# First attention: units by pairs of heads, two logits products issued together

## The chip, the cores and the metric

The kernel runs on one core of one Trainium2 chip. The metric is the device time of one execution in microseconds (us); several runs are timed, and their median is given.

## The reference

The program is two transformer blocks in float32 on one sequence of 512 positions with 1,024 features. The first block mixes by a sparse attention and a gated linear attention and ends in a mixture of 32 experts; the second has two more attentions and 64 experts. The change is in the first block's sparse attention. What it computes, with 8 heads of 64 features and 128 kept keys for each query (cut):

```python
def dsa_attention(q, k, v, iq, ik, iw, rel_bias):
    topk = min(INDEX_TOPK, s_len // 4)
    ...
        score = jnp.where(causal[None], score, -jnp.inf)
        _, idx = lax.top_k(score, topk)
        ...
        logits = jnp.einsum('bqhd,bqkhd->bhqk', qb, k_sel).astype(jnp.float32) * A_HEAD_DIM ** -0.5
        logits = logits + jnp.transpose(bias, (0, 3, 1, 2)).astype(jnp.float32)
        logits = jnp.where(valid[:, None], logits, -jnp.inf)
        p = jax.nn.softmax(logits, axis=-1).astype(v.dtype)
        return jnp.einsum('bhqk,bqkhd->bqhd', p, v_sel)
```

## The kernel before

The program is a row of thirteen stages, each a block in which the five engines run their own lists of instructions and wait for one another by semaphores; the next stage begins when all engines have ended the block. The stage of this case, `attn1`, is the function `attention` (L903), called by `first_attention` (L1024). Two later stages, `mla` and `fox`, call the same function with other arguments.

The stage works in 32 units. A unit is one head h and one block t of 128 queries (t from 0 to 3), and it covers the 128 x (t + 1) keys that those queries may see. The kernel does not gather the kept keys: an earlier stage has left a mask `keep` that holds a large negative number where a key is not kept, and the softmax runs over all keys up to the block. Before, the units are ordered head by head, with t running inside: sizes 128, 256, 384, 512, then the next head's 128.

Each unit passes through these steps:

- POOL adds the head's row of position biases to the mask (L1018) and puts the sum into one of six buffers. After each fourth unit it also does a piece of the gating of the linear attention (`gate_rows`, L1034 and L1037), which has nothing to do with the unit.
- TensorE makes the logits (L935) into bank i % 3 of PSUM. The queries and keys of a head have 64 features, and two heads lie above each other: the even one in partitions 0 to 63, the odd one in partitions 64 to 127 (`pair`, in `first_attention`). In float32 a product runs as two passes, each with its own load of weights, so the trace has two records for one product.
- VectorE adds the mask to the logits and takes the row maximum in one instruction (L991, two records), which is the reading of the logits that the semaphore `scored` counts; then it negates the maximum (L994).
- ScalarE takes the exponential and its row sum (L973) into one of four `probs` buffers.
- TensorE turns the probabilities, one 128 x 128 transpose for each block of keys (L944), into bank 3 + u % 2, and ScalarE copies the result to SBUF (L967), counted by `turned`.
- TensorE multiplies by the values (L954), t + 1 accumulating products of 64 columns, into bank 5 + u % 2.
- VectorE takes the reciprocal of the row sum (L999) and normalises the result into its place (L1001), counted by `normed`.

TensorE's list is a software pipeline written out by hand. In its turn i it issues the logits of unit i, the turns of unit i - 3 and the values of unit i - 5. VectorE's list has in its turn i the reading of unit i, then the normalisation of unit i - 5. ScalarE's has the copy of unit i - 3, then the exponential of unit i. The waits that matter here: logits i wait until unit i - 3 has been read (their bank is free); turns u wait for the exponential of u and the copy of u - 2; values u wait for the copy of u and the normalisation of u - 2. Ahead of its list TensorE runs four products that nobody reads (L928).

The indexer of the stage `mix` is used by the prediction as a row to compare with: its score products (L488, input `heads`, 32 features for each head) take four heads from four quarters of the partitions, one after another.

Of the kernel before, what the change touches and what calls it, by code (L numbers as in the profile page):

```python
# [21 lines left out]
P = 128  # L22
S = 512
T = S // P
# [8 lines left out]
HEADS = 8  # L33
# [176 lines left out]
def row_blocks(I, name, c0, n):  # L210

    return I[name][0].rearrange("(p c) n -> p c n", p=P)[:, :, c0:c0 + n]
# [21 lines left out]
def product(K, mm):  # L234

    mm.then_inc(K.products, 1)
    K.n_products += 1
    return K.n_products
# [7 lines left out]
def chunked(slot, chunks, width):  # L246
    return slot[:, 0:chunks * width].rearrange("p (c n) -> p c n", c=chunks)
# [652 lines left out]

def attention(K, tag, dim, out_col, bias=None, keep=None, loads=(), heads=None, rest=None):  # L903

    nc = K.nc
    s = K.sem
    maxed, expd, turned = s(f"{tag}_max_ready"), s(f"{tag}_probs_ready"), s(f"{tag}_turned_copied")  # L910
    scored, normed = s(f"{tag}_logits_read"), s(f"{tag}_out_normed")
    query, key = heads or (lambda h: K.qt[0:dim, h, :], lambda h: K.kt[0:dim, h, :])
    z = K.scr[:, 3072:4608].rearrange("p (b s) -> p b s", b=3)
    RING = 6
    offsets = K.scr[:, 0:512 * RING].rearrange("p (b s) -> p b s", b=RING)
    offset_ready = s(f"{tag}_offsets_ready")
    probs = K.scr[:, 8192:10240].rearrange("p (b s) -> p b s", b=4)
    turn = K.scr[:, 4608:6144].rearrange("p (b s) -> p b s", b=3)
    mx, neg, rsum, rinv = (K.small[:, 576 + 32 * n:608 + 32 * n] for n in range(4))
    units = [(h, t) for h in range(HEADS) for t in range(T)]  # L920
    N = len(units)
    at_s, at_t, at_o = [], [], []
    with nc.Block(no_gpsimd_drain=True) as block:
        @block.tensor
        def _(pe):

            for _ in range(WARM_UP):
                pe.matmul(K.bank[7][:, :], K.ident[:, :], K.causal[:, :], start=True, stop=True)  # L928
            for i in range(N + 5):
                if i < N:  # L930
                    h, t = units[i]
                    n = P * (t + 1)
                    if i >= 3:
                        pe.wait_ge(scored, i - 2)
                    at_s.append(product(K, pe.matmul(K.bank[i % 3][:, 0:n], query(h)[:, P * t:P * t + P],  # L935
                                                     key(h)[:, 0:n], start=True, stop=True)))
                if 3 <= i < N + 3:
                    u = i - 3
                    h, t = units[u]
                    pe.wait_ge(expd, u + 1)  # L940
                    if u >= 2:
                        pe.wait_ge(turned, u - 1)
                    for k in range(t + 1):
                        mm = pe.transpose(K.bank[3 + u % 2][:, P * k:P * k + P], probs[:, u % 4, P * k:P * k + P],  # L944
                                          K.ident[:, :])
                    at_t.append(product(K, mm))
                if i >= 5:
                    u = i - 5
                    h, t = units[u]
                    pe.wait_ge(turned, u + 1)  # L950
                    if u >= 2:
                        pe.wait_ge(normed, u - 1)
                    for k in range(t + 1):
                        mm = pe.matmul(K.bank[5 + u % 2][:, 0:64], turn[:, u % 3, P * k:P * k + P],  # L954
                                       K.v[:, k, 64 * h:64 * h + 64], start=k == 0, stop=k == t)
                    at_o.append(product(K, mm))

        @block.scalar
        def _(act):
            for i in range(N + 3):  # L960
                if i >= 3:
                    u = i - 3
                    n = P * (units[u][1] + 1)
                    act.wait_ge(K.products, at_t[u])
                    if u >= 3:
                        act.wait_ge(K.products, at_o[u - 3])
                    act.activation(turn[:, u % 3, 0:n], K.bank[3 + u % 2][:, 0:n], ACT.Copy).then_inc(turned, 1)  # L967
                if i < N:
                    n = P * (units[i][1] + 1)
                    act.wait_ge(maxed, i + 1)  # L970
                    if i >= 4:
                        act.wait_ge(K.products, at_t[i - 4])
                    act.activation(probs[:, i % 4, 0:n], z[:, i % 3, 0:n], ACT.Exp, bias=neg[:, i:i + 1],  # L973
                                   accum_out=rsum[:, i:i + 1]).then_inc(expd, 1)

        @block.vector
        def _(dve):
            step = K.dve.on(dve)
            for i in range(N + 5):
                if i < N:  # L980
                    h, t = units[i]
                    n = P * (t + 1)
                    dve.wait_ge(K.products, at_s[i])
                    if i >= 3:
                        dve.wait_ge(expd, i - 2)
                    zi, logits = z[:, i % 3, 0:n], K.bank[i % 3][:, 0:n]
                    mask = K.causal[:, S - n:S]
                    if bias is not None:
                        dve.wait_ge(offset_ready, i + 1)
                        mask = offsets[:, i % RING, 0:n]  # L990
                    dve.tensor_tensor_reduce(zi, logits, mask, 1.0, float(MASKED) * 2, ALU.add, ALU.max,  # L991
                                             mx[:, i:i + 1]).then_inc(scored, 1)
                    dve.wait_ge(scored, i + 1)
                    dve.tensor_scalar(neg[:, i:i + 1], mx[:, i:i + 1], -1.0, None, ALU.mult).then_inc(maxed, 1)  # L994
                if i >= 5:
                    u = i - 5
                    h, t = units[u]
                    dve.wait_ge(expd, u + 1)
                    step(dve.reciprocal(rinv[:, u:u + 1], rsum[:, u:u + 1]))  # L999
                    dve.wait_ge(K.products, at_o[u])  # L1000
                    dve.tensor_scalar(K.hr[:, t, out_col + 64 * h:out_col + 64 * h + 64], K.bank[5 + u % 2][:, 0:64],  # L1001
                                      rinv[:, u:u + 1], None, ALU.mult).then_inc(normed, 1)

        @block.sync
        def _(sp):
            for place, src, arrived in loads:
                sp.dma_start(place, src).then_inc(arrived, 16)

        @block.gpsimd
        def _(pool):  # L1010
            if bias is None:
                return
            pool.wait_ge(K.bias_in, 32)
            for i, (h, t) in enumerate(units):
                n = P * (t + 1)
                if i >= RING:
                    pool.wait_ge(scored, i - RING + 1)
                pool.tensor_tensor(offsets[:, i % RING, 0:n], bias(h)[:, S - n:S], keep[:, t, 0:n],  # L1018
                                   ALU.add).then_inc(offset_ready, 1)
                if rest and i % 4 == 3:  # L1020
                    rest(pool, i // 4)


def first_attention(K):  # L1024
    K.router_in, K.router_loads = K.sem("router1_weights_arrived"), 2
    K.router_w = chunked(K.small[:, 1408:1408 + 36 * KC], KC, 36)
    bias_rows = [a.rearrange("p (h s) -> p h s", h=4) for a in (K.junk.rearrange("p b d -> p (b d)"), K.spare[:, :])]

    def gate_rows(pool, part):
        step = K.pool.on(pool)  # L1030
        t, second = divmod(part, 2)
        o = K.hr[:, t, 512:1024]
        if second:
            step(pool.tensor_tensor(o, o, K.rg[:, t, :], ALU.mult))  # L1034
        else:
            o = o.rearrange("p (h v) -> p h v", h=4)
            step(pool.tensor_tensor(o, o, K.gla_rs[:, 4 * t:4 * t + 4].unsqueeze(2).broadcast_to([P, 4, P]), ALU.mult))  # L1037

    pair = lambda a: lambda h: a[64 * (h % 2):64 * (h % 2) + 64, h // 2, :]
    attention(K, "attn1", 64, 0, bias=lambda h: bias_rows[h // 4][:, h % 4, :], keep=K.keep, rest=gate_rows,  # L1040
              heads=(pair(K.q_pairs), pair(K.k_pairs)),
              loads=[(K.router_w[:, :, 0:4], row_blocks(K.I, "w_router_group", 0, 4), K.router_in),
                     (K.router_w[:, :, 4:36], row_blocks(K.I, "w_router_expert", 0, 32), K.router_in)])
# [1508 lines left out]
```

## Time and profile before

| | |
|---|---|
| Median of 3 runs | 2139.01 us (2130.59, 2139.01, 2141.0) |
| The profiled execution, its own time | 2131.11 us |
| Its span, first to last instruction | 2129.4 us |
| Mean granted clock of TensorE | 0.943 of full speed |
| First logits to last output of the changed stage | 352.5 to 405.3 us from the span's start |

In the trace PE is TensorE's matmul, PEld its load of weights, DVE VectorE, ACT ScalarE, POOL GpSimd and SP SyncE. Times in the timeline are counted from the span's start. A record of TensorE ends where the profiler models its end, some 0.2 us after the next product may start, so the distance from start to start tells more than the length of a record. The name after a tile's `<-` is what is read; tiles that lie in the large buffers are called `big`, `heads` and `small`.

### The profile page before, as it was taken

Reading aid. Unit: us, or ns where it says so; the run is one execution under the profiler, and the core shown is the slowest. Engines: PE = TensorE matmul, PEld = TensorE weight load, DVE = VectorE, ACT = ScalarE, POOL = GpSimd, SP = SyncE. Lnnn points to the kernel's source line nnn. Section 1 sums busy time; section 2 is a strip of 40 time slices with the busy share of each in tenths; the row PEclk is TensorE's granted clock in tenths of the full one; section 3 lists DMA queues with packets and bytes.
Section 4 is the critical chain, followed back from the end, with each engine's and each line's share of the span. In section 5 each row is a group of like instructions: output and inputs, shape, how many; then the busy total and the mean of one; then the engine's idle time right before and its main releaser. Section 6 shows DMA issues by size and latency. Waiting matters only on the chain. (4 is left out here: it accounts for less than half of the span.)

```text
span 2129.4 us, 27141 instructions
## 1 busy us (share of the span) xinstructions
PE 1938.6 (91%) x8322; PEld 1324.2 (62%) x8322; DVE 1204.0 (57%) x2222; ACT 952.8 (45%) x1620; POOL 586.8 (28%) x435
## 2 busy tenths in 40 slices
PE   7989988998999997689998989989999999999992
PEld 3534434685777675367876877557766666666661
DVE  1654403536777774246164335467777777776763
ACT  2411213524656553356264323256655555555551
POOL 4799995201222222000000000022222222222211
PEclk9698989988999999799999999999999999999996
DMA  5353332263999993211202235459999999999973
GB/s 179 117 169 137 119 119 82 77 243 126 326 334 333 327 325 121 91 50 41 80 6 79 85 114 198 158 187 343 338 340 323 330 337 329 329 326 325 318 256 100
DMA packets 120531, 437.46 MB, mean 205 GB/s; under 512 B 31920, under 2 KB 36416, under 8 KB 83328
## 3 DMA queue, kind: packets, MB, share of 16 engines
q1 hardware_dynamic: 92760, 402.69, 51.1%
q0 software_dynamic: 27648, 33.67, 7.1%
q8 instruction: 46, 0.75, 0.1%
q14 instruction: 37, 0.30, 0.0%
q10 hardware_dynamic: 40, 0.05, 0.0%
HBM read 442.51 MB, written 63.48 MB: 238 GB/s over the span
## 5 line engine op out<-in xcount | busy, mean ns | idle before, releaser
L1620 DVE TENSOR_TENSOR big_parts<-big,h_cols_parts 128x1024 fp32r<-128x1024 f32 x384 | 460.3, 1223 | 136.7 <-ACT h_cols_parts L1673 126.0
L1673 ACT ACTIVATE h_cols_parts<-big 128x1024 fp32r<-128x1024 f32 x384 | 395.1, 1056 | 103.9 <-PE bank L1579 56.0
L1610 PE MATMUL bank<-big,heads 128*128 128x512 f32 x768 | 352.7, 602 | 1.5 <-ACT heads L1681 1.5
L1577 PE MATMUL bank<-h_cols_parts,heads_parts 128*128 128x512 f32 x768 | 310.5, 404 | 20.3 <-DVE heads_parts L1641 20.0
L1884 POOL DMA_INDIRECT acc_scratch<-heads,small x96 | 159.0, 1656 | 615.6 <-DVE small L1651 374.8
L1579 PE MATMUL bank<-h_cols_parts,heads_parts 128*128 128x512 f32 x768 | 301.7, 393 | 0.0
L1578 PE MATMUL bank<-big_parts,heads_parts 128*128 128x512 f32 x768 | 300.8, 392 | 0.0
L1610 PEld LDWEIGHTS bank<-big,heads 128*128 128x128 f32 x768 | 138.3, 190 | 139.8 <-issue 137.8
L1706 ACT ACTIVATE heads<-bank 128x512 f32<-128x512 f32 x96 | 57.4, 598 | 324.7 <-DMA acc_scratch<-heads,small 247.7
L1711 POOL MEMSET heads<- 128x2048 f32 x2 | 3.6, 1806 | 645.4 <-POOLq L1192 645.4
L1577 PEld LDWEIGHTS bank<-h_cols_parts,heads_parts 128*128 128x128 f32 x768 | 145.8, 190 | 53.0 <-DVE heads_parts L1641 13.0
L488 PE MATMUL bank<-big,h_cols 128*128 128x512 f32 (+1 forms) x384 | 167.8, 593 | 0.0
L1579 PEld LDWEIGHTS bank<-h_cols_parts,heads_parts 128*128 128x128 f32 x768 | 145.2, 189 | 31.7
L1578 PEld LDWEIGHTS bank<-big_parts,heads_parts 128*128 128x128 f32 x768 | 145.5, 189 | 27.6
L1723 POOL DMA_INDIRECT heads<-h_scratch,small x96 | 112.6, 1173 | 169.1 <-DVE small L1651 148.3
L488 PEld LDWEIGHTS bank<-big,h_cols 128*128 128x128 f32 x384 | 75.7, 218 | 89.8 <-issue 89.2
L1641 DVE TENSOR_TENSOR heads_parts<-bank,heads_parts 128x512 fp32r<-128x512 f32 x192 | 123.2, 684 | 3.5 <-ACT heads_parts L1699 3.5
L1102 PE MATMUL bank<-big_parts,heads_parts 128*128 128x512 f32 x288 | 115.5, 401 | 0.0
L1590 PEld LDWEIGHTS bank<-ident,heads 128*128 128x128 f32 x768 | 98.4, 191 | 23.5 <-DMA heads<-h_scratch,small 15.4
L1590 PE MATMUL bank<-ident,heads 128*128 128x128 f32 x768 | 102.8, 277 | 8.0 <-DMA heads<-h_scratch,small 7.1
L1699 ACT ACTIVATE heads_parts<-bank 128x512 fp32r<-128x512 f32 x192 | 103.3, 594 | 9.9 <-PE bank L1590 9.9
L1649 DVE TENSOR_SCALAR small<-bank 128x1 int32<-128x1 f32 x96 | 21.2, 220 | 128.5 <-DMA acc_scratch<-heads,small 127.1
(387 smaller groups left out, 3040.8 us busy)
## 6 DMA issues: line engine op xcount, KB each, us to landing
big<-in_w_exp_down_dram SPq DMA_DIRECT2D x96, 1024.0 KB
big<-in_w_exp_gate_dram SPq DMA_DIRECT2D x96, 1024.0 KB
big<-in_w_exp_up_dram SPq DMA_DIRECT2D x96, 1024.0 KB
big<-in_w_in_dram SPq DMA_DIRECT2D x13, 2048.0 KB, 8.8
junk<-in_w_mod_dram SPq DMA_DIRECT2D x12, 1024.0 KB, 5.1
spare<-in_w_mod_dram SPq DMA_DIRECT2D x12, 1024.0 KB, 5.2
big<-in_w_out_dram SPq DMA_DIRECT2D x4, 2048.0 KB, 10.4
h_scratch<-h_rows SPq DMA_DIRECT2D x8, 512.0 KB, 2.6
```

The source lines that it names most:

```text
L488: mm = pe.matmul(out, lhsT, rhs, start=c == 0, stop=c == len(lhs_rhs) - 1)
L1102: pe.matmul(banks[t][:, :], a_high, low, start=False, stop=False)
L1577: pe.matmul(b_au[b][:, :], x_high, gu_high[:, :, c, :], start=c == 0, stop=False)
L1578: pe.matmul(b_au[b][:, :], x_high, gu_low[q][:, :, c, :], start=False, stop=False)
L1579: mm = pe.matmul(b_au[b][:, :], x_low, gu_high[:, :, c, :], start=False, stop=c == KC - 1)
L1590: mm = pe.transpose(b_xt[half][:, P * k:P * k + P], xg[:, b, 4 * half + k::KC], K.ident[:, :])
L1610: mm = pe.matmul(b_y[half][:, :], hidt[:, b, P * j:P * j + P], dn[q][:, j, 512 * half:512 * half + 512], start=j == 0, stop=j == FH - 1)
L1620: dve.tensor_tensor(gu_low[q][:, :, part, :], gu[q][:, :, part, :], gu_high[:, :, part, :].bitcast(F32), ALU.subtract).then_inc(w_low, 1)
L1641: dve.tensor_tensor(xt_low[:, b, part], b_xt[half][:, :], xt_high[:, b, part].bitcast(F32), ALU.subtract).then_inc(xt_low_ready, 1)
L1673: act.activation(gu_high[:, :, part, :], gu[q][:, :, part, :], ACT.Copy).then_inc(w_high, 1)
L1723: pool.indirect_dma_start(out=xg[:, b, :], out_offset=None, in_=K.h_dram, in_offset=bass.IndirectOffsetOnAxis(idx[:, q:q + 1], 0), bounds_ ...
L1884: return pool.indirect_dma_start(out=K.acc_dram, out_offset=bass.IndirectOffsetOnAxis(at, 0), in_=rows, in_offset=None, bounds_check=S - 1 ...
```

## The change

`attention` gets an argument `pairs`, 1 where it isn't given and 2 in the first attention. It sets the order of the units: with 2, the heads are taken two by two, and for each block t the even head's unit is followed by the odd head's. So sizes run 128, 128, 256, 256, 384, 384, 512, 512. All engines follow this order. TensorE's list is issued in steps of `pairs` turns: with 2 it has the logits of units i and i + 1, then turns i - 3, values i - 5, turns i - 2, values i - 4. With 1 the order of the instructions is the old one. The bodies of the three parts, their waits and their buffers stay as they were.

```diff
-    units = [(h, t) for h in range(HEADS) for t in range(T)]
+    units = [(h + odd, t) for h in range(0, HEADS, pairs) for t in range(T) for odd in range(pairs)]
...
-            for i in range(N + 5):
-                if i < N:
...
+            def logits(i):
+                if not 0 <= i < N:
+                    return
+                h, t = units[i]
+                n = P * (t + 1)
+                if i >= 3:
+                    pe.wait_ge(scored, i - 2)
+                at_s.append(product(K, pe.matmul(K.bank[i % 3][:, 0:n], query(h)[:, P * t:P * t + P],
+                                                 key(h)[:, 0:n], start=True, stop=True)))
+
+            def turns(u):
...
+                pe.wait_ge(expd, u + 1)
+                if u >= 2:
+                    pe.wait_ge(turned, u - 1)
...
+            def values(u):
...
+                pe.wait_ge(turned, u + 1)
+                if u >= 2:
+                    pe.wait_ge(normed, u - 1)
...
+            for i in range(0, N + 6, pairs):
+                for odd in range(pairs):
+                    logits(i + odd)
+                for odd in range(pairs):
+                    turns(i - 3 + odd)
+                    values(i - 5 + odd)
...
-    attention(K, "attn1", 64, 0, bias=lambda h: bias_rows[h // 4][:, h % 4, :], keep=K.keep, rest=gate_rows,
+    attention(K, "attn1", 64, 0, bias=lambda h: bias_rows[h // 4][:, h % 4, :], keep=K.keep, rest=gate_rows, pairs=2,
```

## Rows read from the trace of the kernel before

**Rows 1.** The page, busy time, share of the span and instructions.
```profile
PE 1938.6 (91%) x8322; PEld 1324.2 (62%) x8322; DVE 1204.0 (57%) x2222; ACT 952.8 (45%) x1620; POOL 586.8 (28%) x435
```
**Rows 2.** Sums over the stage: busy (instructions) per engine, granted clock, DMA share, GB/s.
```profile
352.40:405.40 53.00, 52.48 (x305) 36.84 (x304) 32.25 (x160) 31.71 (x96) 30.58 (x33) 1.00 0.00 1
```
**Rows 3.** Groups by line in the same stretch: busy, mean ns | idle before, releaser.
```profile
L935 PE MATMUL bank<-heads 64*128 64x128 f32 (+3 forms) x64 | 24.9, 477 | 0.0
L954 PE MATMUL bank<-heads,big 128*128 128x64 f32 x160 | 21.2, 265 | 0.0
...
L991 DVE CUSTOM_DVE_ANT_0 big<-bank,big 128x128 f32<-128x128 f32 (+3 forms) x32 | 15.7, 491 | 18.0 <-PE bank L935 16.8 <-ACT big L973 1.0
L944 PE MATMUL bank<-ident,big 128*128 128x128 f32 x80 | 15.6, 293 | 0.0
```
**Rows 4.** TensorE's timeline over one head: start, us, line, count.
```profile
374.20 0.49 PE L935 MATMUL bank<-heads 64*128 64x128 f32 x2
374.62 0.44 PE L944 MATMUL bank<-ident,big 128*128 128x128 f32 x2
...
378.92 1.12 PE L935 MATMUL bank<-heads 64*128 64x512 f32 x2
379.97 0.33 PE L944 MATMUL bank<-ident,big 128*128 128x128 f32 x1
...
380.85 0.48 PE L935 MATMUL bank<-heads 64*128 64x128 f32 x2
```
**Rows 5.** The same timeline at the stage's end and the next stage's start.
```profile
402.70 2.17 PE L954 MATMUL bank<-heads,big 128*128 128x64 f32 x18
...
405.67 3.77 PE L1144 MATMUL bank<-ident,h_rows 128*128 128x128 f32 x32 [0.79 <-PEq L923]
```
**Rows 6.** The same timeline at the stage's start.
```profile
352.49 2.42 PE L935 MATMUL bank<-heads 64*128 64x128 f32 x8
354.85 0.33 PE L944 MATMUL bank<-ident,big 128*128 128x128 f32 x1
```
**Rows 7.** TensorE's timeline at the indexer's scores, in two short windows.
```profile
63.74 0.80 PE L488 MATMUL bank<-heads 32*128 32x256 f32 x3
...
64.33 0.64 PE L488 MATMUL bank<-heads 32*128 32x256 f32 x3
64.58 1.06 PE L488 MATMUL bank<-small,gain 16*128 16x512 f32 x1
```
**Rows 8.** Weight loads of the four products ahead of the stage, one each pass.
```profile
347.76 0.33 PEld L928 LDWEIGHTS bank<-causal,ident 128*128 128x128 f32 x1 [0.52 <-issue]
348.62 0.33 PEld L928 LDWEIGHTS bank<-causal,ident 128*128 128x128 f32 x1 [0.52 <-issue]
```
**Rows 9.** VectorE's timeline: the first reading, and one 512-column unit.
```profile
353.01 0.29 DVE L991 CUSTOM_DVE_ANT_0 big<-bank,big 128x128 f32<-128x128 f32 x1 [7.68 <-PE bank L935]
...
366.78 0.69 DVE L991 CUSTOM_DVE_ANT_0 big<-bank,big 128x512 f32<-128x512 f32 x1 [0.70 <-PE bank L935]
...
367.78 0.28 DVE L1001 TENSOR_SCALAR h_rows<-bank,small 128x64 f32<-128x64 f32 x1
368.08 0.29 DVE L991 CUSTOM_DVE_ANT_0 big<-bank,big 128x128 f32<-128x128 f32 x1
```
**Rows 10.** POOL by line: count, duration ns min/median/max, first and last start.
```profile
L1018 POOL TENSOR_TENSOR big<-junk,keep_mask x16: 452/858/1268, 345.9 to 363.8; 128x128 f32<-128x128 f32 x4, 128x256 f32<-128x256 f32 x4, 128x384 f32<-128x384 f32 x4, 128x512 f32<-128x512 f32 x4
...
L1034 POOL TENSOR_TENSOR h_rows<-h_rows,big x4: 1260/1264/1273, 355.6 to 391.6; 128x512 f32<-128x512 f32 x4
...
L1037 POOL TENSOR_TENSOR h_rows<-h_rows,small x4: 1037/1043/1052, 349.2 to 384.9; 128x512 f32<-128x512 f32 x4
```
**Rows 11.** Sums before and during the indexer's scores, columns as in rows 2.
```profile
55.00:62.00 7.00, 7.00 (x34) 6.97 (x34) 0.00 (x0) 0.39 (x3) 6.55 (x6) 0.50 0.15 58
62.00:82.00 20.00, 20.00 (x54) 10.28 (x54) 13.30 (x19) 10.82 (x24) 11.89 (x9) 0.50 0.60 211
```
**Rows 12.** TensorE's timeline before the scores.
```profile
57.73 4.20 PE L488 MATMUL bank<-big,h_cols 128*128 128x8 f32 x19
```

More of the change, by code:

```diff
@@ L898, with attention @@
 EXP_LIMIT = 80.0
-def attention(K, tag, dim, out_col, bias=None, keep=None, loads=(), heads=None, rest=None):
+def attention(K, tag, dim, out_col, bias=None, keep=None, loads=(), heads=None, rest=None, pairs=1):
     nc = K.nc
@@ L928, in _ @@
                 pe.matmul(K.bank[7][:, :], K.ident[:, :], K.causal[:, :], start=True, stop=True)
-            for i in range(N + 5):
-                if i < N:
[L931 to L956, printed above, removed]
@@ new lines, in logits @@
+            def logits(i):
[8 more added lines that the diff above has]
+            def turns(u):
+                if not 0 <= u < N:
+                    return
+                h, t = units[u]
+                pe.wait_ge(expd, u + 1)
+                if u >= 2:
+                    pe.wait_ge(turned, u - 1)
+                for k in range(t + 1):
+                    mm = pe.transpose(K.bank[3 + u % 2][:, P * k:P * k + P], probs[:, u % 4, P * k:P * k + P],
+                                      K.ident[:, :])
+                at_t.append(product(K, mm))
@@ new lines, in values @@
+            def values(u):
+                if not 0 <= u < N:
+                    return
+                h, t = units[u]
+                pe.wait_ge(turned, u + 1)
+                if u >= 2:
+                    pe.wait_ge(normed, u - 1)
+                for k in range(t + 1):
+                    mm = pe.matmul(K.bank[5 + u % 2][:, 0:64], turn[:, u % 3, P * k:P * k + P],
+                                   K.v[:, k, 64 * h:64 * h + 64], start=k == 0, stop=k == t)
+                at_o.append(product(K, mm))
```

## The prediction

> **What bounds the kernel now.** I read the page's table of engines first. TensorE is busy for 91% of the span, no other engine above 57% [rows 1]; but that is a mean over thirteen stages, so the second view is the sum over the first attention alone, from its first logits to its last output. There TensorE is busy 52.48 of 53.00 us at full granted clock, VectorE 32.25, ScalarE 31.71, POOL 30.58, and the DMA engines move nothing [rows 2]. So in this stage the order and cost of what TensorE runs set the time, and nothing is being loaded that a shorter stage could collide with. The next stage starts when the stage's last block ends (its first product waited for that, [rows 5]), so what the stage loses the kernel loses.
>
> The third view groups TensorE's work by line: the logits products cost most (64 records, two passes for each of 32), then the values products (160), then the turns (80) [rows 3]. The fourth is TensorE's timeline over one head. Two logits of the same block 6.65 us apart (374.20 and 380.85) are the period of four units [rows 4]. I split it:
> - A logits product of 128 columns lasts 0.42 us up to the turn behind it (374.20 to 374.62), one of 512 columns 1.05 (378.92 to 379.97). 384 more columns in two passes cost 0.63, so 0.82 to 0.83 ns per column and pass, 2.13 us for the 1,280 columns of a head's four products.
> - Values: 18 passes in 2.17 us, a record being 0.27 long, are 0.11 each. Turns: 32 in 3.77 us, also 0.11 [rows 5]. A head has 20 and 10: 3.3 us.
> - Left over: 6.65 - 2.13 - 3.3 = 1.2 us, 0.30 for each of the four visits that TensorE pays to a logits product between turns and values. The reader sees half of it in the 128-column product: 0.42 us for 0.21 of columns [rows 4].
>
> That the 0.30 belongs to the visit and not to the product is seen at the stage's start, where four logits products run back to back: 2.36 us up to the first turn (352.49 to 354.85) for 2.13 us of columns, so one extra of 0.2, not four [rows 6].
>
> **The change, part by part.** *Fewer visits.* Today the first head's four products are one visit and the other 28 are alone: 29. Afterwards the first four still stand together (two pairs with no turn between) and 14 pairs follow: 15. 14 x 0.30 = 4.2 us less.
>
> *Two products at once.* The even head of a pair lies in partitions 0 to 63, the odd one in 64 to 127, and the banks i % 3 of two neighbours differ. No pair of 64-row logits is in this trace. The nearest rows are the indexer's scores, products of 32 rows whose heads lie in different quarters: three first passes of 256 columns stand within 0.80 us, their three second passes start together at 64.33 [rows 7]. The stage ran at half clock, where 512 columns take 0.86 us (347.76 to 348.62, [rows 8]), so six passes of 256 one after another would need 2.57 us; here they take 1.23, from 63.74 to 64.33 + 0.64. The bounds are nothing (they run one after another) and half of all the columns' time: 8 heads x 2.13 / 2 = 8.5 us. I take 8.5, since the nearest rows show full overlap.
>
> *What is added.* The second product's wait now stands ahead of two turns and two values products on TensorE's queue; it asks for the reading of the logits three units before. If it is late, those four are late, then ScalarE's copies and VectorE's normalisations. At the start it is late once: the fourth product asks for the first reading, which starts at 353.01 and takes 0.29 [rows 9], so it begins at about 353.4 where the third ends at 353.25, and with its own load and columns turns come about 0.7 us later than unhindered. Later on, a period of eight units is 2 x 3.3 + 2.13 + 4 x 0.30 = 9.9 us of TensorE where it was 13.3. VectorE needs for a 512-column unit 1.30 us from reading to next reading (366.78 to 368.08, [rows 9]); with the mean reading of 0.49 in place of 0.69 [rows 3] that is 1.10 per unit, 8.8 of 9.9. That is cover, but thin: the reading of a pair's second half stands behind a normalisation that waits for a values product. Going once through eight units with these durations, counted from the visit to the pair of 128 columns: the 512-column pair is ready at 8.9 us, its first half is read by 9.7, a normalisation follows, the second half is read from 10.2 to 11.0, and the next normalisation ends at 11.5, while the next pair's logits have been ready since 10.5. So VectorE is 0.9 us behind there, and recovers over the next two units. The wait that comes nearest is that of a values product at 11.7 for the normalisation that ended at 11.5: 0.2 us to spare. The logits' own waits have 0.3 us or more. For sixteen steps with such margins I give back 0.8 us (bounds: nothing, and one 512-column unit of VectorE, 1.30, for each of 15 steps, 19.5).
>
> *What is moved at no cost.* POOL makes the masks in the new order, alternating heads, with the same durations: 32 masks at a mean of 0.86 and the gating pieces at 4 x 1.26 and 4 x 1.04 are 36.7 us [rows 10]. It starts at 345.9, 6.6 us before the first logits [rows 6, 10], and the stage will still take some 41 us, so it stays ahead; without that lead it would be the second bound, 9.2 us per eight units. No DMA moves: the queue of SP has two router loads at the stage's start, unchanged. The two later attention stages call the function with pairs of one, and get the same order of instructions: nothing.
>
> The sum: -4.2 - 8.5 + 0.7 + 0.8 = **-11.2 us**. The profiled execution took 2131.1 us for a span of 2129.4, so it would be 2119.9. The runs shown have a median of 2139.0 (2130.6 to 2141.0), 7.9 above the profiled one; the time to forecast is that of such runs, 2139.0 - 11.2 = **2127.8**.
>
> **The rivals.** *A, the forecast*: full overlap, TensorE sets the pace. Its own range is 9.5 to 12.7 us less (two stalls doubled, or none), 2118.4 from the profiled time to 2129.5 from the median.
>
> *B, starts in order.* The second product's first pass can start only when the first product's second pass does: three passes' time instead of two, 4.3 us instead of 8.5, in all -7.0: 2132.0. Against it: the scores' first passes begin at 63.74, before the second pass of an earlier product at 64.58, and the three second passes stand behind the three first ones [rows 7]. The Trainium skill (TensorE: Matmul & The Clock Gate, section The mechanism) states that matmuls start and end strictly in program order. By that rule B is right; the trace disagrees at 63.74 and 64.58.
>
> *C, no overlap*: only the visits go. -4.2 + 0.7 = -3.5: 2135.5. Nothing in the trace speaks for it but that these are 64 rows by 128 columns, which never ran side by side here.
>
> *D, VectorE takes over as the bound.* If half of 15 steps' possible 1.30 us is waited for, 9.8 us come back: -12.7 + 0.7 + 9.8 = -2.2: 2136.8. For it: 8.8 us of work in a period of 9.9, in fixed order. Against: all waits that I followed had come in time. The Trainium skill (TensorEngine Tiling (Array Packing), section PSUM Bottleneck) warns that packing speeds up TensorE and leaves the emptying of PSUM as it was; no run here has shown that yet.
>
> *E, the clock: slower.* TensorE's granted clock was 0.50 during the scores, narrow products side by side, for 20 us without rising [rows 11]. If the paired logits let it fall in the attention, the 41 us left would double: -11.2 + 41 = +30, 2169. It decides against the change when more than 22 us of the stage run at half clock, and by over 0.5% above 44. Against: the clock had fallen before the scores, during products of 8 columns [rows 11, 12], and the attention of today with its 64-row and 64-column products holds 1.00 throughout [rows 2].
>
> **How the numbers follow.** Chances: A 0.64, B 0.12, C 0.08, D 0.11, E 0.05. The likeliest gives 2128. A measurement of this kernel can tell about 0.5% from no change, 10.7 us, and the runs shown differ by as much as that (10.4 us). A lies just beyond the line, so I give it 0.6 to be seen as faster; B 0.25 with its 7.0 us, C and D 0.1. Faster: 0.38 + 0.03 + 0.02 = 0.43. Slower: most of E and a little of D, 0.05. Within 0.5%: the rest, 0.52. The range goes from A's best in the lower frame, with 1 us for the half-clock stretch behind the stage (it may grow or shrink as the stage ends elsewhere), 2117, to D and C in the upper frame, 2138; E and the ends of the scatter are left out.
>
> **What would show it.** In the trace after: both logits of a pair start within hundredths of a microsecond and the turn follows about as soon as it did after one (A); the odd one's first pass with the even one's second (B); one behind the other (C). The eight-unit period should be 10 us, the stage's end near 394 instead of 405.3, TensorE's idle time in it under 2 us; more of it, ended by VectorE, is D. A granted clock below 1.00 there is E. I am wrong if the period stays above 11, or if the stage ends near 394 and a later stage gives the time back.

## The result, and the profile after

The changed kernel took 2116.15 us (median of 6 runs, 2111.14 to 2120.58) where the kernel before, run beside it, took 2136.53 (6 runs, 2130.59 to 2141.0): ratio 0.9904, 95% interval 0.9881 to 0.9927, 20.4 us faster. Forecast were 2127.8 us and 11.2 us less. The direction is right, the size is not, and the time lies 0.8 us below the range.

The profiled execution took 2116.95 us for a span of 2115.2. The page's table of engines and, below it, the sum over the stage from its first logits to its last output, and three stretches in it (columns as in [rows 2], per engine busy time and instructions, then granted clock, DMA share, GB/s):

```profile
PE 1923.6 (91%) x8322; PEld 1313.6 (62%) x8322; DVE 1204.1 (57%) x2222; ACT 951.6 (45%) x1620; POOL 589.6 (28%) x435
```
```profile
354.71:395.80 41.09, 40.43 (x305) 31.58 (x304) 30.66 (x160) 31.33 (x96) 30.37 (x33) 1.00 0.01 2
...
360.00:370.00 10.00, 10.00 (x80) 7.97 (x79) 7.78 (x42) 8.02 (x25) 9.84 (x13) 1.00 0.01 2
370.00:380.00 10.00, 10.00 (x81) 7.98 (x79) 7.75 (x44) 7.91 (x25) 9.84 (x13) 1.00 0.01 2
```

The stage took 41.09 us; before, it took 52.78 by the same measure, from 352.49 [rows 6] to the last output at 405.27. That is **11.7 us less, against 11.2 in the forecast's sum**. TensorE is still busy all the time in the middle of the stage, at a granted clock of 1.00, and VectorE for 7.8 of 10 us. So it is the same bound with less to do, and the page's 91% for TensorE says nothing of it: its busy time fell by 15.0 us and the span by 14.2. POOL is busy for 9.84 of these 10 us, more than VectorE, but it makes its masks ahead: its last record in the stage starts at 385.18, and the profile shows no engine waiting for it.

The groups by line answer to [rows 3] (busy, mean ns | idle before):

```profile
L959 PE MATMUL bank<-heads,big 128*128 128x64 f32 x160 | 21.1, 266 | 0.0
...
L1003 DVE CUSTOM_DVE_ANT_0 big<-bank,big 128x128 f32<-128x128 f32 (+3 forms) x32 | 15.6, 486 | 8.9 <-PE bank L936 8.5
L947 PE MATMUL bank<-ident,big 128*128 128x128 f32 x80 | 15.0, 285 | 0.3 <-ACT big L979 0.2
...
L936 PE MATMUL bank<-heads 64*128 64x128 f32 (+3 forms) x64 | 13.4, 480 | 0.0
```

The same view with the logits' shapes kept apart, first of the kernel after, then of the kernel before:

```profile
L936 PE MATMUL bank<-heads 64*128 64x512 f32 x16 | 4.5, 641 | 0.0
L936 PE MATMUL bank<-heads 64*128 64x384 f32 x16 | 3.7, 535 | 0.0
L936 PE MATMUL bank<-heads 64*128 64x256 f32 x16 | 3.4, 422 | 0.0
L936 PE MATMUL bank<-heads 64*128 64x128 f32 x16 | 2.0, 322 | 0.0
```
```profile
L935 PE MATMUL bank<-heads 64*128 64x512 f32 x16 | 8.9, 634 | 0.0
L935 PE MATMUL bank<-heads 64*128 64x384 f32 x16 | 7.2, 528 | 0.0
L935 PE MATMUL bank<-heads 64*128 64x256 f32 x16 | 5.5, 422 | 0.0
L935 PE MATMUL bank<-heads 64*128 64x128 f32 x16 | 3.9, 322 | 0.0
```

Read the two columns of numbers against each other. The mean of one record is the same as before (641 and 634 ns for 512 columns), while the busy time of the group has halved (4.5 and 8.9): the same work, lying two deep. Only the 256 columns gained less: one of their four pairs came apart at the stage's start (below). TensorE's timeline over one period of eight units (it answers to [rows 4]):

```profile
360.68 0.49 PE L936 MATMUL bank<-heads 64*128 64x128 f32 x4
361.10 0.55 PE L947 MATMUL bank<-ident,big 128*128 128x128 f32 x3
...
363.03 0.70 PE L936 MATMUL bank<-heads 64*128 64x256 f32 x4
363.67 0.66 PE L947 MATMUL bank<-ident,big 128*128 128x128 f32 x4
...
365.83 0.92 PE L936 MATMUL bank<-heads 64*128 64x384 f32 x4
366.67 0.33 PE L947 MATMUL bank<-ident,big 128*128 128x128 f32 x1
...
368.17 1.13 PE L936 MATMUL bank<-heads 64*128 64x512 f32 x4
369.23 0.44 PE L947 MATMUL bank<-ident,big 128*128 128x128 f32 x2
...
370.49 0.38 PE L936 MATMUL bank<-heads 64*128 64x128 f32 x2
```

Each visit holds four passes (x4) where it held two, and the turn behind it follows as soon as it did behind one product: 0.42 us for the 128-column pair (361.10 - 360.68), 1.06 for the 512-column pair (369.23 - 368.17), where one product took 0.42 and 1.05 [rows 4]. The second product of a pair costs 0.01 us at most. The period is 370.49 - 360.68 = 9.81 us, forecast 9.9. In a window from 360.65 to 360.75 the row reads:

```profile
360.68 0.38 PE L936 MATMUL bank<-heads 64*128 64x128 f32 x2
```

Two passes have started there; the other two start within 360.88 to 360.91, and in the trace only these two carry the count of a finished product, so they are the second passes. In the program's order the first head's two passes come ahead of the second head's, so the second head's first pass has passed the first head's second one. That decides against the rival of starts in order. The Trainium skill (TensorE: Matmul & The Clock Gate, section The mechanism) states that matmuls start and complete in program order. Counted pass by pass, these records disagree with it, as [rows 7] did; counted product by product they do not, since both starts come together and then both ends.

### The profile page after: what moved, and what is told of

Same layout as the page of the kernel before. It is cut to its first block and busy times, and to the rows that moved or that the text cites. A ratio compares the mean times of both kernels' runs of the same rounds, so it can differ in the third digit from the quotient of the medians.

```text
span 2115.2 us, 27141 instructions
## 1 busy us (share of the span) xinstructions
PE 1923.6 (91%) x8322; PEld 1313.6 (62%) x8322; DVE 1204.1 (57%) x2222; ACT 951.6 (45%) x1620; POOL 589.6 (28%) x435
## 5 line engine op out<-in xcount | busy, mean ns | idle before, releaser
L1735 POOL DMA_INDIRECT heads<-h_scratch,small x96 | 117.6, 1225 | 147.3 <-DVE small L1663 124.8
L488 PEld LDWEIGHTS bank<-big,h_cols 128*128 128x128 f32 x384 | 73.8, 212 | 87.4 <-issue 86.8
L1602 PE MATMUL bank<-ident,heads 128*128 128x128 f32 x768 | 104.6, 279 | 16.0 <-DMA heads<-h_scratch,small 15.6
## 6 DMA issues: line engine op xcount, KB each, us to landing
big<-in_w_out_dram SPq DMA_DIRECT2D x4, 2048.0 KB, 10.3
```

Source lines behind the costliest of these rows:

```text
L488: mm = pe.matmul(out, lhsT, rhs, start=c == 0, stop=c == len(lhs_rhs) - 1)
L1602: mm = pe.transpose(b_xt[half][:, P * k:P * k + P], xg[:, b, 4 * half + k::KC], K.ident[:, :])
L1735: pool.indirect_dma_start(out=xg[:, b, :], out_offset=None, in_=K.h_dram, in_offset=bass.IndirectOffsetOnAxis(idx[:, q:q + 1], 0), bounds_ ...
```

## The experiments

For each kernel the table gives the stage (first logits to last output), the block behind it (from its first turn to the first experts) and the second experts, in the one profiled execution, and mean and count of its runs; what a pause adds, from the stage's first logits to the first turn of the next block, stands behind a plus. Rows with the same letter ran on one chip, in turns with the kernel before, whose mean there is in the last column.

| kernel | stage | block behind | second experts | mean of runs | before there |
|---|---|---|---|---|---|
| before (a) | 52.78 | 86.8 | 699.9 | | 2136.1 (6) |
| changed (a) | 41.09 | 83.9 | 696.3 | 2115.5 (6) | 2136.1 (6) |
| r1, before (b) | 52.78 | 84.7 | 702.6 | 2131.8 (12) | 2131.2 (31) |
| r2, changed (b) | 41.09 | 83.6 | 699.6 | 2113.8 (8) | 2131.2 |
| r3, same half (b) | 48.32 | 83.7 | 697.1 | 2125.3 (12) | 2131.2 |
| r4, order only (b) | 52.80 | 84.8 | 708.7 | 2133.1 (12) | 2131.2 |
| r5, pause (c) | 41.09 + 12.6 | 84.0 | 696.3 | 2129.4 (12) | 2130.8 (17) |
| r6, short values (c) | 43.54 | 82.1 | 695.0 | 2120.5 (6) | 2130.8 |
| r7, quads (c) | 40.94 | 83.7 | 699.0 | 2116.7 (6) | 2130.8 |
| r8, changed (c) | 41.09 | 83.7 | 696.4 | 2114.6 (6) | 2130.8 |
| r9, before (d) | 52.79 | 84.7 | 703.4 | 2129.4 (12) | 2131.0 (25) |
| r10, changed (d) | 41.09 | 83.9 | 697.4 | 2117.5 (7) | 2131.0 |
| r11, four banks (d) | 41.09 | 81.1 | 697.3 | 2119.9 (12) | 2131.0 |
| r12, pairs, short values (d) | 35.14 | 83.9 | 697.4 | 2113.7 (7) | 2131.0 |
| r13, before with pause (e) | 52.78 + 12.6 | 86.8 | 699.4 | 2142.3 (9) | 2126.7 (19) |
| r14, long pause (e) | 41.09 + 38.3 | 86.7 | 697.1 | 2156.1 (6) | 2126.7 |
| r15, before (e) | 52.78 | 86.8 | 696.8 | 2128.8 (12) | 2126.7 |

The stage repeats within 0.02 us from execution to execution; the total does not repeat within 5. So what happens in the stage is read from the traces, and the totals serve only for what lies outside it.

**Scatter of the frame: r1 and r2.** Both kernels unchanged.

> The unchanged kernel against itself, to see how far two sets of runs of one program stand apart and to have a second trace of it. Theory 1 (the attention gives all of the gain, the rest of the measured 20 us is scatter): within 5 us of the kernel before, either sign. Theory 2 (the shorter attention also shortens later stages): the same, 0; but the stages behind the attention last as long as in the first trace, within 3 us.

> The changed kernel again. Theory 1 (the gain is the attention's 11 to 12 us, the rest scatter): 10 to 14 us faster than the kernel before. Theory 2 (later stages give some 8 us on top, each time): 18 to 22 us faster, and a second trace in which the stages behind the attention are together 6 us or more shorter than in both traces of before.

r1: median 2132.66, ratio 1.0007 [0.9983, 1.003], as both theories had it. r2: 2113.34, ratio 0.9925 [0.9901, 0.9949]: between the two theories, 17.4 us by the means. But the kernel before was at 2131.02 here (median of 31, 2118.95 to 2140.13), 8 us under the 2139.0 on which the forecast stood.

**Visits without overlap: r3.** Pairs, adjacent as in the change, but of two heads that lie in the same 64 partitions (0 and 2, 1 and 3, and so on):

```
-    units = [(h + odd, t) for h in range(0, HEADS, pairs) for t in range(T) for odd in range(pairs)]
+    firsts = (0, 1, 4, 5) if pairs == 2 else range(HEADS)
+    units = [(h + 2 * odd, t) for h in firsts for t in range(T) for odd in range(pairs)]
```

> Pairs of heads 0 and 2, 1 and 3, and so on: the order of sizes, the steps and the waits are those of the change, but both heads of a pair lie in the same half of the partitions. Theory A (the two products overlap because they lie in different halves): the two products run one behind the other, a period of eight units is 12.1 us instead of 9.8, and only the visits are saved: 3 to 5 us faster than before. Theory S (adjacency alone is what pays): as fast as the change. The rest that the attention does not explain stays whatever it is, 0 or some 8 us more.

Stage 48.32: 4.46 us less than before and 7.23 more than the change; ratio 0.998 [0.9963, 0.9997]. TensorE's timeline of r3 shows the visits of four passes to two products of one half:

```profile
371.50 0.71 PE L937 MATMUL bank<-heads 64*128 64x128 f32 x4
...
374.07 1.13 PE L937 MATMUL bank<-heads 64*128 64x256 f32 x4
375.13 0.66 PE L948 MATMUL bank<-ident,big 128*128 128x128 f32 x4
...
380.27 1.98 PE L937 MATMUL bank<-heads 64*128 64x512 f32 x4
382.18 0.44 PE L948 MATMUL bank<-ident,big 128*128 128x128 f32 x2
...
383.44 0.71 PE L937 MATMUL bank<-heads 64*128 64x128 f32 x4
384.08 0.55 PE L948 MATMUL bank<-ident,big 128*128 128x128 f32 x3
```

The same four passes of 512 columns take 1.91 us to the next turn where the change takes 1.06; 128 columns take 0.64 and 0.42. One after another they cost 2 x 0.85 and 2 x 0.21, plus 0.21 for the visit; side by side 0.85 and 0.21, plus the same 0.21. So the overlap here needs the two halves of the partitions, and adjacency alone saves only visits. The two terms of the sum are told apart: visits 4.5 us, overlap 7.2. Theory A stands, S falls.

**Order without adjacency: r4.** The units in the order of the change, the loop as before:

```
-            for i in range(0, N + 6, pairs):
-                for odd in range(pairs):
-                    logits(i + odd)
-                for odd in range(pairs):
-                    turns(i - 3 + odd)
-                    values(i - 5 + odd)
+            for i in range(N + 6):
+                logits(i)
+                turns(i - 3)
+                values(i - 5)
```

> The units in the order of the change, but TensorE's list as before: one logits product, one unit's turns, one unit's values. Forecast from the sum: as many visits as before, no two products side by side, a period of 13.3 us, no change within 2 us. If the order alone pays (sizes that come in twos keep the engines better fed), 3 us or more faster; if later stages gain from something else than the shorter attention, that shows here too.

Stage 52.80, ratio 1.0003 [0.9976, 1.003]; the group of its logits is as busy as before (24.9 us). The new order by itself changes nothing, though the first turn comes as early in it as in the change (1.59 us behind the first logits).

```profile
L936 PE MATMUL bank<-heads 64*128 64x128 f32 (+3 forms) x64 | 24.9, 480 | 0.0
```

**Is the stage worth more than its length? r5, r6, r8.** r5 is the change with unread products behind the stage:

```
                     values(i - 5 + odd)
+            if pairs == 2:
+                for _ in range(15):
+                    pe.matmul(K.bank[7][:, :], K.ident[:, :], K.causal[:, :], start=True, stop=True)
```

> The changed kernel with 15 unread products of 128x512 behind the last values product of the first attention, so that the stage is as fast as in the change but the next stage starts some 11 to 13 us later, about where it starts in the kernel before. Theory 1 (the stage's gain goes into the total one to one, and the rest of the difference lies in how the stages behind it happen to run): total about 12 us above the changed kernel's, near 2126. Theory 2 (what the kernel gained beyond the stage comes from the later stages starting earlier): total back at the kernel before, near 2131. Theory 3 (some later stage makes up for late starts): less than 8 us above the changed kernel.

r6 is the kernel before with part of the values left out; r8 is the change again:

```
-                    for k in range(t + 1):
+                    first = t if rest else 0
+                    for k in range(first, t + 1):
```

> The kernel before, whose first attention leaves out the values products of all key blocks but the diagonal one: 48 products of 80 fewer, 96 passes at 0.11 us, 10.6 us less of TensorE in the stage, with the old order of units and no pair of logits. It shortens the stage by about as much as the change, by another way. If the total falls by more than the stage does (14 to 18 us), the extra belongs to a shorter stage, whatever made it shorter; if by 10 to 11, the extra belongs to the paired kernel or to scatter. Theory D's part: if VectorE or ScalarE were near their bound at this pace, the stage would lose less than 10.6.

> The changed kernel once more, as the base for the other three in the same call. Theory 1 (stage alone, some 12 to 14 us with what hangs on it): ratio to the kernel before 0.9935 to 0.9945. Theory 2 (a systematic remainder of 4 to 5 us outside the stage): 0.9910 to 0.9925.

r5 took 2129.4, 14.1 us above the changed kernel's mean of 2115.3 (27 runs of a to d), for 12.6 us put in, and 1.4 below the kernel before: between theories 1 and 2, which stand 5 us apart. r6: stage 9.2 us shorter (10.6 expected), total 10.3 us less by the means, ratio 0.9952 [0.9936, 0.9967]. A pass of values is worth 0.11 as expected, for four units take 381.86 - 376.56 = 5.30 us instead of 6.65, with 12 passes fewer; of the missing 1.4 us, 0.9 is TensorE's idle time near the stage's start and end (1.26 us, 0.39 before). r8: 0.9925 [0.9906, 0.9944], on the side of theory 2. Nothing settled; a block that differs is seen below.

**Fewer visits still: r7.** Two pairs per visit, a fourth bank for logits, ScalarE's and VectorE's order shifted to suit:

```
+    score = (0, 1, 2, 7) if pairs == 2 else (0, 1, 2)
+    turn_lag, out_lag = (4, 7) if pairs == 2 else (3, 5)
...
+            group = 4 if pairs == 2 else 1
+            for i in range(0, N + 8, group):
+                for odd in range(group):
+                    logits(i + odd)
+                for odd in range(group):
+                    turns(i - turn_lag + odd)
+                    values(i - turn_lag - 2 + odd)
```

> The changed kernel with four logits products per visit (both heads of a pair, two tiles), a fourth bank for the logits, and turns, values, copies and normalisations one to two units later in their order. 8 visits where the change has 15. Theory visits (0.30 us for each time that TensorE turns from values to logits and back): stage 2.1 to 2.4 us shorter, and the late fourth product at the start gone (0.3): about 38.5 us from first logits to last output where the change has 41.1; total 2 to 3 us below the changed kernel. Rival waits (VectorE reads four logits in a row while TensorE wants the next): stage 41 us or longer, with TensorE idle for VectorE.

Stage 40.94: of the 2.4 us only 0.15 are left. TensorE's timeline at its start and in the middle:

```profile
349.57 3.66 PE L939 MATMUL bank<-heads 64*128 64x128 f32 x16
353.16 0.44 PE L950 MATMUL bank<-ident,big 128*128 128x128 f32 x2
353.95 0.41 PE L950 MATMUL bank<-ident,big 128*128 128x128 f32 x2 [0.35 <-ACT big L983]
...
364.80 0.93 PE L939 MATMUL bank<-heads 64*128 64x128 f32 x8
365.66 0.55 PE L950 MATMUL bank<-ident,big 128*128 128x128 f32 x3
...
374.50 0.93 PE L939 MATMUL bank<-heads 64*128 64x128 f32 x8
```

The first turn comes 3.59 us after the first logits (1.60 in the change), since eight products now stand ahead of it and some of them wait for readings. The period is 9.70 us instead of 9.81, and TensorE is idle for 2.0 us of the stage (0.7 in the change). The rival of waits holds: a larger group saves visits and pays for them at the start and between its units.

**The fourth product at the start: r11.** The change with the fourth bank alone.

> The changed kernel with a fourth bank for the logits, so that the second product of a pair asks for the reading of four units before instead of three. If the late fourth product costs what the trace of the changed kernel shows, the stage is 0.3 us shorter, 40.8; if the forecast's 0.7 us for the start and 0.8 us for thin margins lie somewhere in the stage, up to 1.5 us shorter, 39.6. The total moves by less than can be measured.

Stage 41.09, as without it. TensorE's timeline at the start of the change and of r11:

```profile
354.71 1.57 PE L936 MATMUL bank<-heads 64*128 64x128 f32 x8
356.31 0.33 PE L947 MATMUL bank<-ident,big 128*128 128x128 f32 x1
```
```profile
352.76 0.93 PE L938 MATMUL bank<-heads 64*128 64x128 f32 x8
354.36 0.33 PE L949 MATMUL bank<-ident,big 128*128 128x128 f32 x1 [0.67 <-ACT big L987]
```

The logits are done 0.64 us sooner (0.93, not 1.57), and then TensorE sits idle for 0.67 us until ScalarE has the first exponentials: the first turn stands 1.60 us behind the first logits in both. The late fourth product of the forecast is real, and hidden.

**How near is VectorE? r12.** The change with the values left out as in r6.

> The changed kernel with the values products of all key blocks but the diagonal one left out (as in the earlier run on the kernel before), which takes 9 to 10 us from TensorE. If TensorE still sets the pace, the stage takes 31 to 32 us. If VectorE (8.8 us of work in eight units by the forecast's sum) or POOL (9.2 us in eight units, with some 6 us of lead) comes next as the bound, it takes 34 to 37 us, with TensorE idle for them: that tells how far the paired stage is from the rival in which VectorE takes over.

Stage 35.14, in the window of the second theory. VectorE's timeline, with three rows of it:

```profile
366.77 0.68 DVE L1004 CUSTOM_DVE_ANT_0 big<-bank,big 128x512 f32<-128x512 f32 x1
...
367.96 0.68 DVE L1004 CUSTOM_DVE_ANT_0 big<-bank,big 128x512 f32<-128x512 f32 x1
...
374.65 0.68 DVE L1004 CUSTOM_DVE_ANT_0 big<-bank,big 128x512 f32<-128x512 f32 x1
```

No row in this stretch shows idle time before it: VectorE works without a gap, and eight units take it 374.65 - 366.77 = 7.88 us (1.19 for one of 512 columns, to 367.96). That is VectorE's floor under the paired stage, 1.9 us below its period of 9.81. So the rival in which VectorE takes over as the bound had a real place, and was one values saving away. The Trainium skill's warning (TensorEngine Tiling (Array Packing), section PSUM Bottleneck), that packing leaves the emptying of PSUM as it was, agrees with the traces of the two kernels: VectorE's reading group has 15.7 us before [rows 3] and 15.6 after.

**What lies outside the stage: r9, r10, r13 to r15.** The kernels unchanged (r9, r10, r15), and with unread products behind the stage, 15 in the kernel before (r13) and 45 in the changed one (r14), as in r5.

> The kernel before once more, for its scatter and for a further trace of the stages behind the first attention. Theory remainder (the paired kernels gain 3 to 5 us outside the stage and the block behind it): the second experts take 700 us or more here and under 700 in the paired kernel of this call. Theory scatter: the second experts' lengths of the two kernels overlap, and the ratios of this call come nearer to what stage and next block explain, 13.9 us.

> The changed kernel once more. Theory scatter: 13 to 15 us below the kernel before in this call, ratio 0.9930 to 0.9940. Theory remainder: 16 to 18 us below, ratio 0.9915 to 0.9925. In both the stage takes 41.1 us and the granted clock behind it is 0.50 for 3.4 us, where the kernel before has 6.8.

> The kernel before with 15 unread products of 128x512 behind the last values product of the first attention: stage as before, the next stage 12.7 us later (as measured with the same products on the changed kernel), at about 418 us. Theory late start (the second experts take longer the later they begin): second experts 703 us or more, total 15 us or more above the kernel before. Theory clock (products up to the stage's end keep the next block's half-clock stretch at 3.4 us): next block 84.0 instead of 84.7 and more, total 11 to 12 above. Theory neither: 12.7 above.

> The changed kernel with 45 unread products behind the first attention, 38 us: next stage at about 430 us, later than in any kernel so far. Theory late start: second experts above 703 us, total more than 40 us above the changed kernel's 2115.9. Theory kernel (what lies outside the stage belongs to the paired order): second experts 696 to 700, total 38 to 39 above. The total then is 2154.

> The kernel before once more, for a further trace in the same call. Theory late start: second experts over 700 us if they start after 1389 us. Theory scatter: 695 to 709 whatever their start.

r10 came out at 0.9941 [0.9921, 0.9962], 13.5 us by the means: scatter. r9's second experts at 703.4 and r10's at 697.4 spoke for the remainder once more, but r15, the same program as r9, has 696.8, and r14, which starts its second experts later than any other kernel (at 1421.8 us), has 697.1. Late start falls. Whether they belong in part to the kernel stays open: the four traces of the changed kernel have 696.3 to 699.6, in the mean 697.4, the four of the kernel before 696.8 to 703.4, in the mean 700.7, so the ranges overlap and the means lie 3.3 us apart. r14 took 40.7 us more than the changed kernel, for 38.3 put in and 2.9 more in the block behind: one to one. r13's total is 11.9 us above the mean of all the kernel before's runs, 2130.4, and 15.6 above those of its own set: no more exact than that. Its second experts (699.4) speak against late start, and its block behind (86.8, not 84.0) against theory clock.

The block behind the stage is the one place outside where a difference has a reason in the trace. Sums over equal stretches from its first turn, before and after:

```profile
410.00:413.00 3.00, 0.00 (x0) 0.00 (x0) 1.90 (x4) 0.95 (x2) 0.00 (x0) 1.00 0.00 0
413.00:417.00 4.00, 3.05 (x7) 2.47 (x8) 3.79 (x7) 3.74 (x8) 0.00 (x0) 0.54 0.61 177
417.00:421.00 4.00, 4.00 (x12) 3.09 (x12) 1.11 (x2) 0.00 (x0) 0.00 (x0) 0.60 1.00 310
421.00:425.00 4.00, 4.00 (x19) 3.29 (x19) 0.17 (x1) 0.90 (x2) 0.00 (x0) 1.00 1.05 427
```
```profile
400.00:404.00 4.00, 0.00 (x0) 0.00 (x0) 2.69 (x6) 1.95 (x4) 0.00 (x0) 1.00 0.02 5
404.00:408.00 4.00, 3.52 (x9) 2.80 (x10) 4.00 (x8) 3.27 (x7) 0.00 (x0) 0.57 0.70 215
408.00:412.00 4.00, 4.00 (x19) 3.33 (x18) 0.64 (x2) 0.00 (x0) 0.00 (x0) 1.00 0.98 314
```

Here TensorE has turned its columns and is idle for 4.5 us by its timeline, until VectorE has split the next weights; then the granted clock is 0.50 (1.2 GHz), before for 6.8 us (still 0.60 in the mean from 417 to 421, 12 passes), after for 3.4 (1.00 from 408 to 412, 19 passes). In the four profiled executions of the changed kernel the block takes 83.6 to 83.9 us, in the four of the kernel before 84.7 to 86.8, about 2.0 us apart by the means. The last of the products on split weights starts 58.0 us behind the block's first turn before and 56.8 after (means of the four), so 1.2 of the 2.0 us lie in this stretch. The rest comes later in the block, where the granted clock is 0.50 once more around the router's products. Of the kernel before, then of the changed one:

```profile
470.00:480.00 10.00, 9.31 (x34) 7.36 (x34) 2.35 (x16) 2.48 (x3) 0.00 (x0) 0.50 0.69 244
```
```profile
461.00:471.00 10.00, 9.88 (x26) 6.31 (x27) 5.28 (x35) 1.56 (x3) 0.00 (x0) 0.58 0.78 274
```

This second stretch at half clock lasts 10.2 us in the four traces of the changed kernel, 13.7 in two of the kernel before (86.8); in the other two (84.7) it begins only some 6 us ahead of the block's end. In r11, with the shortest block (81.1), it lasts 3.4. The first stretch is not tied to the pairs: with the long pause (r14) the paired kernel has 86.7 and 6.8 us at half clock.

## Why the prediction was right in the stage and wrong in the total

**Visits**: forecast 4.2, measured 4.5 (r3; 0.32 for each of the 14 visits saved, where 0.30 was forecast). Right.

**Two products at once**: full overlap, right. Per eight units r3 takes 383.44 - 371.50 = 11.94 us and the change 9.81: 2.13 less, exactly the 2.13 us of a head's columns that the forecast wanted gone from two heads. Over the stage it is 7.2 and not 8.5, for which the forecast had the right sum through two terms: the **wait at the start** (0.7) is there, but what sets the first turn is ScalarE's first exponentials and not the bank (r11), so that its size came out is luck; the **thin margins** (0.8) cost less, TensorE waited for 0.3 us in its turns. The forecast's own range for A has 9.5 where its terms give 9.7 (12.7 less twice 1.5), which changes nothing.

**Rivals.** Starts in order, no overlap and a falling clock are refuted by the timeline, by r3 and by a granted clock of 1.00 throughout. VectorE did not take over; r12 puts it 1.9 us per eight units away. The forecast thought it nearer (8.8 of 9.9 us), because it took 1.30 us for a unit of 512 columns from [rows 9]; without a gap such a unit takes 1.19, and the mean one 7.88 / 8 = 0.99 instead of 1.10.

**How the numbers follow: this step failed.** The forecast took its time from the median of the three runs shown, 2139.0, against which it set the profiled execution's 2131.1, and treated both as bounds of the frame. All 134 runs of the kernel before, over five sets, have a mean of 2130.4, and the sets' means lie between 2126.7 and 2136.1; the three runs were high. By that frame the same sum gives 2119.2. By the means of all sets the error of 11.6 us can be laid out as follows: frame 8.6; stage 0.5; the block behind it 2.0, of which the half-clock stretch stood in the range with 1 us but not in the sum; 0.5 left. That split is no proof: in the first set alone, where the kernel before has a median of 2136.5, the frame gives 2.5 of the 11.6, stage and block 3.4, and the cause of the other 5.7 stays open. The range failed with it: its low end was the profiled execution less the best sum and 1 us, which left nothing for the scatter below that one execution.

**What the change is worth.** 27 runs of the changed kernel have a mean of 2115.3. In the four sets that ran both kernels the change gives 13.5 to 20.6 us, 16.9 by the mean of the sets. 11.7 of it are the stage, 2.0 the block behind. The other 3.2 us are of the size of the scatter and about what the second experts differ by in the traces (3.3), and no cause was found; the first set's difference is the largest of four because the kernel before ran high in it. No kernel here is measurably better than the change.

## What to carry to other kernels

Two float32 products that use different halves of the partitions and write different banks ran side by side here once they stood next to each other on TensorE's queue (1.06 us for two of 512 columns, 1.05 for one); look for pairs of heads that are already stored that way, and order the loop so that they meet. When a stage is bound by one engine, price it per period from the timeline and read the gain there: this stage repeats within hundredths of a microsecond where the runs of the whole program lie between 2118 and 2144 us. The frame needs as much care as the sum: with three runs shown, let the range hold the scatter of all of them and of the profiled execution, on both sides.

## What the runs showed of the hardware that was not expected

- The cost of a visit to a logits product, 0.21 us up to the next turn, is the same for one product, for two side by side and for two one after another (0.42, 0.42 and 0.64 us for 128 columns).
- The second head's passes start within hundredths of a microsecond of the first head's, in both passes of float32, and the pair takes as long as one of them.
- With a bank more, the four products at the start take 0.93 us instead of 1.57, and the stage gains nothing.
- How long TensorE ran at half clock behind the stage (3.4 or 6.8 us) was not tied to the pairs: 3.4 in the changed kernel, 6.8 with 38 us of products more behind it. In every trace whose next block began at 402.5 us or before it was 3.4, in every one that began at 405.6 or later 6.8. What decides it was not tried.
